# Reordering the first projections, the first chunk's V and the end of the convolution in a hybrid decoder layer

### What does this kernel compute?

```python
# x (1, 8192, 2048) f32, mem (1, 256, 2048) f32
h = rmsnorm(x, norm_g)
(cv_a, cv_b, cv_gate, fq, fk, fv, f_logit, fox_gate, mq, mem_gate) = split(h @ w_in)   # widths 512 x3, 1024 x3, 8, 1024, 512 x2

u = cv_a * sigmoid(cv_b)
u = causal_depthwise_conv(u, conv_w, conv_b)               # 31 taps, 512 channels
u = silu(layernorm(u, conv_ln_g, conv_ln_b))
y_conv = (u @ w_conv_pw) * silu(cv_gate)

logf = log_sigmoid(f_logit + b_f)                          # forgetting attention, causal, 8 heads
y_fox = fox_attention(fq, fk, fv, logf) * silu(fox_gate)

mk, mv = split(rmsnorm(mem, mem_norm_g) @ w_mem_kv)        # 4 heads, 256 memory tokens
y_mem = memory_attention(mq, mk, mv) * silu(mem_gate)

x = x + concat(y_conv, y_fox, y_mem) @ w_out
return rmsnorm(x, final_g)
```

### What does the change do?

- The memory's gain row is no longer spread over the partitions by TensorE and VectorE at the start; it is loaded whole when tile 10 is. ScalarE computes one square root ahead of its first tile.
- The norm of each tile is multiplied out in two halves with a count for each; transposes are slots of half a tile, put between the first norms; the copies of the first four tiles are shared out anew between ScalarE and VectorE.
- The first products: "b" of block 2 is put among those on the first four tiles, and the products on tiles 4 to 7 of blocks 0, 1 and 2 are of 256 columns (`qc` 3 and 4), each behind two tiles. Tile 4's load waits for weight block 1, and blocks 3 and 4 are loaded behind tile 7.
- The convolution's last 24 steps, two each, stand behind the first 12 memory steps; before, the last 14 stood behind the first 7. The LayerNorm's sums move behind step 12.
- The LayerNorm's 1/sqrt is Ln and Exp on ScalarE; before, it was Sqrt on ScalarE and a reciprocal on VectorE.
- V of the first chunk (12 products of 16 matmuls, slots V0) stands between weight blocks 20 and 21, the two halves of the convolution's gate; before, it was the start of the second stage. Between its evictions are the normalising steps U, and beside them the scaling of K's weights.
- The memsets of V cover the columns of ones alone.

The diff, cut to its core:

```diff
@@ -168,6 +168,9 @@
...
+SLOTS[0] = [s for s in SLOTS[0] if s[0] != "V"]
...
@@ -329,7 +332,8 @@
...
-                return t % 2 == 0 or (t, half) == (3, 1)
+
+                return (t, half) in ((1, 1), (2, 0), (2, 1)) if t < 4 else t % 2 == 0
...
@@ -394,36 +398,46 @@
...
-            oslots += [("N", 0), ("N", 1), ("N", 2), ("N", 3), ("T", 0), ("T", 1), ("T", 2), ("T", 3), ("N", 4), ("N", 5)]
...
-            put("b", 0, 0, 0)
-            oslots += [("T", 4), ("N", 6)]
-            put("b", 0, 1, 0)
-            oslots += [("T", 5), ("N", 7)]
-            put("a", 1, 0, 0)
-            oslots += [("T", 6)]
-            put("a", 1, 1, 0)
-            oslots += [("T", 7), ("N", 8)]
-            put("b", 0, 0, 1)
+            def tboth(t):
+                return [("T", t, 0), ("T", t, 1)]
+
+            oslots += [("N", 0), ("T", 0, 0), ("N", 1), ("T", 0, 1), ("N", 2), ("T", 1, 0), ("N", 3), ("T", 1, 1), *tboth(2), *tboth(3)]
+            for t in range(2):
+                put("b", 0, t, 0)
+            oslots += [("N", 4), ("N", 5)]
+            for t in range(2):
+                put("a", 1, t, 0)
+            put("b", 2, 0, 0)
+            oslots += tboth(4)
+            oslots += [("N", 6)]
+            put("b", 2, 1, 0)
+            oslots += tboth(5)
+            oslots += [("N", 7)]
+            for wi, kind in ((0, "b"), (1, "a")):
+                put(kind, wi, 0, 3)
+                put(kind, wi, 1, 3)
+                if wi == 0:
+                    oslots += tboth(6)
+            put("b", 2, 0, 3)
+            oslots += tboth(7)
+            oslots += [("N", 8)]
+            put("b", 2, 1, 3)
+            put("b", 0, 0, 4)
+            put("b", 0, 1, 4)
             oslots += [("N", 9)]
-            put("b", 0, 1, 1)
-            put("a", 1, 0, 1)
-            oslots += [("T", 8)]
-            put("a", 1, 1, 1)
-            oslots += [("T", 9)]
-            put("b", 2, 0, 0)
-            put("b", 2, 0, 1)
+            put("a", 1, 0, 4)
+            put("a", 1, 1, 4)
+            oslots += tboth(8)
+            put("b", 2, 0, 4)
+            oslots += tboth(9)
+            put("b", 2, 1, 4)
             for t in range(2):
                 put("b", 0, t, 2)
             for t in range(2):
                 put("a", 1, t, 2)
-            put("b", 2, 1, 0)
             oslots += [("CV", 0, 6)]
-            put("b", 2, 1, 1)
-            put("b", 2, 0, 2)
-            put("b", 2, 1, 2)
+            for t in range(2):
+                put("b", 2, t, 2)
...
@@ -433,7 +447,7 @@
...
-            oslots += [("T", 10), ("T", 11), ("CV", 16, 110)]
+            oslots += [*tboth(10), *tboth(11), ("CV", 16, 100)]
...
@@ -458,36 +472,41 @@
                 oslots.append(("MP", r))
                 if r % 2 == 1 and r < 15:
                     oslots.append(("MS", r // 2 + 1))
-                if r < 7:
-                    oslots.append(("CV", 110 + 2 * r, 112 + 2 * r))
+                if 100 + 2 * r < 124:
+                    oslots.append(("CV", 100 + 2 * r, min(100 + 2 * (r + 1), 124)))
                 if r == 6:
                     oslots.append(("RS",))
-                if r == 8:
+                if r == 12:
                     oslots += [("LA",), ("LS",)]
-                if r in (9, 11):
+                if r == 13:
                     for qc in range(2):
-                        put("lm" if r == 9 else "lq", None, 0, qc)
-                if r in (13, 14):
-                    oslots.append(("SR", r - 13))
-                if r >= 12:
-                    oslots.append(("FK", fk))
-                    fk += 1
-            for i in range(8):
-                if 1 <= i < 5:
+                        put("lm", None, 0, qc)
+                if r == 15:
+                    for qc in range(2):
+                        put("lq", None, 0, qc)
+            for i in range(4):
+                if i >= 1:
                     for j in (2 * i - 2, 2 * i - 1):
                         put("ymt", None, j, 0)
-                put("g", 20 + i // 4, i // 2 % 2, i % 2)
+                put("g", 20, i // 2 % 2, i % 2)
+                if i < 2:
+                    oslots.append(("SR", i))
+            for j in (6, 7):
+                put("ymt", None, j, 0)
+            for n in range(12):
+                oslots.append(("V0", n // 3, n % 3))
+                if n % 3 < 2:
+                    oslots.append(("U", 2 * (n // 3) + n % 3))
                 oslots.append(("FK", fk))
                 fk += 1
-                if i < 4:
-                    oslots.append(("U", i))
-                if 1 <= i < 5:
-                    oslots.append(("US", i - 1))
+                if n % 3 == 2:
+                    oslots.append(("US", n // 3))
+            for i in range(4, 8):
+                put("g", 21, i // 2 % 2, i % 2)
+                oslots.append(("FK", fk))
+                fk += 1
             for i in range(8):
                 put("pw", None, i // 2, i % 2)
-                if i % 2 == 1:
-                    oslots.append(("FK", fk))
-                    fk += 1
             assert fk == 16
 
...
@@ -547,10 +580,14 @@
             def p2_sync(e):
                 for t in range(NTL):
                     if t >= 4:
-                        e.wait_ge(s_h, t - 3)
+                        e.wait_ge(s_h, 2 * (t - 3))
                     if t == 0:
-                        e.dma_start(out=grow[0][0:1, :], in_=g_rep_d[0:1, :]).then_inc(d_grep, 16)
-                        e.dma_start(out=grow[1][0:1, :], in_=mg_rep_d[0:1, :]).then_inc(d_mg, 16)
+                        e.dma_start(out=grow[0:1, :], in_=g_rep_d[0:1, :]).then_inc(d_grep, 16)
+                    if t == 4:
+                        e.wait_ge(d_wb[1][0], 16)
+                        e.wait_ge(d_wb[1][1], 16)
+                    if t == 10:
+                        e.dma_start(out=mg_rep[:], in_=mg_rep_d).then_inc(d_mg, 16)
                     if t == 1:
                         e.dma_start(out=ident[:], in_=ident_d).then_inc(d_ident, 16)
                     e.dma_start(out=xb[t % 4][:], in_=tile_src(t)).then_inc(d_xb[t % 4], 16)
@@ -587,10 +624,12 @@
                 load_half(0, 0)
                 e.wait_ge(d_xb[3], 16)
                 load_half(0, 1)
-                for wi in range(1, 5):
-                    load(wi)
-                e.wait_ge(s_h, 10)
-                for wi in range(5, 20):
+                load(1)
+                load(2)
+                e.wait_ge(d_xb[3], 32)
+                for wi in range(3, 20):
+                    if wi == 5:
+                        e.wait_ge(s_h, 20)
                     load(wi)
                     if wi == 18:
                         e.wait_ge(s_omm, last_of[16])
...
-                for b in range(2):
-                    e.wait_ge((d_grep, d_mg)[b], 16)
-                    for n in range(4):
-                        if b == 1:
-                            e.wait_ge(s_gbe, n + 1)
-                        e.matmul(out=pmo[n][:], lhsT=ones_f[0:1, :], rhs=grow[b][0:1, n * 512:(n + 1) * 512], start=True, stop=True).then_inc(s_gbm, 1)
...
                 for slot in oslots:
                     if slot[0] == "T":
-                        t = slot[1]
...
-                            inst.then_inc(s_tr, 1)
+                        e.wait_ge(s_h, 2 * t + half + 1)
+                        if t in (2, 3):
+                            e.wait_ge(s_gbe, 4)
+                        elif t > 3:
+                            e.wait_ge(*tr_evac(t - 4 if t < 6 else t - 2, half))
+                        for kk in range(8):
+                            k = half * 8 + kk
+                            inst = e.transpose(out=tbank(t, half)[:, kk, :], in_=hb[t % 4][:, k * 128:(k + 1) * 128], identity=ident[:])
+                        inst.then_inc(s_tr, 1)
                     elif slot[0] == "MS":
                         a = slot[1]
...
+                    elif slot[0] == "V0":
+                        v_waits(e, 0, slot[1], slot[2])
+                        for part in range(8):
+                            v_products(e, 0, slot[1], slot[2], part)
...
-                        elif mi == 0:
-                            e.wait_ge(s_gbe, 8)
-                        if kind == "b" and qc < 2:
-                            e.wait_ge(*tr_evac(4 * qc + 2, 1))
-                            e.wait_ge(*tr_evac(4 * qc + 3, 0))
+                        if kind == "b" and qc == 0:
+                            e.wait_ge(*tr_evac(2, 0))
+                            e.wait_ge(*tr_evac(3, 0))
+                        if kind == "b" and qc in (3, 4):
+                            e.wait_ge(*tr_evac(2 * qc - 2, 1))
+                            e.wait_ge(*tr_evac(2 * qc - 1, 1))
...
-                                    inst = e.matmul(out=pm_[:], lhsT=w_t[:, t, k, :], rhs=hTo[:, k, qc * 512:(qc + 1) * 512],
+                                elif qc != 2:
+                                    lo, hi = span(qc)
```

(151 more changed lines are left out.)

38 lines of the change are left out of this document (11 added, 27 removed).

### Where does the old version spend its time?

One profiled execution on the slowest core, in us unless ns is written; L12 is line 12 of the kernel. 1 busy time (PEld: TensorE's weight loads), 2 busy tenths in 40 slices (PEclk: granted clock), 3 DMA queues, 4 the chain that ended last, 5 costly groups with the idle time before them and its releaser, 6 DMA issues.

```text
span 1631.7 us, 33033 instructions; the slowest of 8 cores (1621.4 to 1631.7 us)
## 1 busy us (share of the span) xinstructions
PE 1601.3 (98%) x10984; PEld 968.8 (59%) x10984; DVE 760.2 (47%) x1825; ACT 935.4 (57%) x1862; POOL 65.1 (4%) x101
## 2 busy tenths in 40 slices
PE   7999999999999999999999999999999999999997
PEld 4565884455656565656565656656565665665443
DVE  5399997522434343334333434343343343343444
ACT  6543343624868686868686867666464654622432
POOL 1001100120000000000000000000000000001000
PEclk9999999999999999999999999999999999999999
DMA  9999965685605060606061524425062351739442
GB/s 244 224 180 210 200 158 91 146 204 138 141 10 134 14 149 14 143 14 149 21 150 22 142 43 114 68 95 130 27 162 47 109 129 44 143 55 210 172 150 83
DMA packets 51572, 190.89 MB, mean 117 GB/s; under 512 B 8018, under 2 KB 12754, under 8 KB 44114
## 3 DMA queue, kind: packets, MB, share of 16 engines
q0 software_dynamic: 13792, 65.54, 25.4%
q1 hardware_dynamic: 33028, 118.51, 23.4%
q10 hardware_dynamic: 4592, 4.72, 0.9%
HBM read 241.70 MB, written 12.58 MB: 156 GB/s over the span
## 4 chain that ended last, share of the span: by engine, by line
PE 86%; DMA 9%; ACT 2%; issue 2%; DVE 1%; POOL 0%; SPq 0%; ACTq 0%; DVEq 0%; POOLq 0%
PE pm L1110 25%; PE pm L1096 23%; PE pmm L712 8%; PE pO L1144 8%; PE pS L1131 7%; PE pm L1162 6%; PE pmm L706 5%; DMA xp<-x_all 4%; DMA wv<-w_out 2%; DMA wb<-w_pack 2%; DMA xp<-w_in 1%; PE pmm L715 1%; DMA xb<-x_own 1%; ACT P L1228 1%; ACT xp L266 1%
## 5 line engine op out<-in xcount | busy, mean ns | idle before, releaser
L1096 PE MATMUL pm<-wv,xT 128*128 128x384 bf16 (+1 forms) x3072 | 515.5, 309 | 0.0
L1110 PE MATMUL pm<-xT,wk 128*128 128x512 bf16 x2048 | 505.8, 379 | 0.0
L1225 ACT ACTIVATE P<-pS,bdg,rstd 128x128 bf16<-128x128 f32 x512 | 233.3, 456 | 279.3 <-PE pS L1131 194.8
L1096 PEld LDWEIGHTS pm<-wv,xT 128*128 128x128 bf16 x3072 | 285.6, 98 | 116.9
L1110 PEld LDWEIGHTS pm<-xT,wk 128*128 128x128 bf16 x2048 | 184.6, 98 | 148.4
L1228 ACT ACTIVATE P<-pS,bnd,rstd 128x384 bf16<-128x384 f32 (+2 forms) x448 | 264.6, 591 | 0.0
L1144 PEld LDWEIGHTS pO<-V,P 128*128 128x128 bf16 x2304 | 189.2, 98 | 121.6 <-issue 7.4
L1144 PE MATMUL pO<-V,P 128*128 128x129 bf16 x2304 | 256.7, 221 | 1.0 <-DVE P L1323 0.7
L1131 PE MATMUL pS<-qT,KT 128*128 128x384 bf16 (+3 forms) x768 | 250.2, 326 | 4.7 <-ACT P L1228 3.9
L1231 ACT ACTIVATE P<-pS,bnd,rstd 128x384 bf16<-128x384 f32 (+2 forms) x256 | 170.0, 672 | 90.4 <-PE pS L1131 78.6
L1262 DVE CAST KT<-pm 128x512 bf16<-128x512 f32 x128 | 88.5, 691 | 234.8 <-PE pm L1110 234.7
(11 more groups left out here) (151 smaller groups left out, 890.0 us busy)
## 6 DMA issues: line engine op xcount, KB each, us to landing
xp<-x_all SPq DMA_DIRECT2D x128, 512.0 KB, 4.9
xT<-x_t POOLq DMA_DIRECT2D x32, 1024.0 KB, 11.7
wb<-w_pack POOLq DMA_DIRECT2D x44, 512.0 KB, 16.1
xp<-w_in SPq DMA_DIRECT2D x32, 512.0 KB, 8.2
xb<-x_own SPq DMA_DIRECT2D x8, 1024.0 KB, 12.7
xo<-x_own SPq DMA_DIRECT2D x8, 1024.0 KB, 6.4
out<-obuf SPq DMA_DIRECT2D x15, 512.0 KB, 2.7
wv<-w_out POOLq DMA_DIRECT2D x8, 512.0 KB, 20.7
```

The lines of the kernel that those rows point to most:

```text
L1096: inst = e.matmul(out=pm[gi % 2][:, 0:w], lhsT=x_[:, k, i * 128:(i + 1) * 128], rhs=wv[:, k, c0:c0 + w], start=(k == 0), stop=(k == 15))
L1110: inst = e.matmul(out=pm[gi % 2][:], lhsT=wk[:, k, h * 128:(h + 1) * 128], rhs=x_[:, k, :], start=(k == 0), stop=(k == 15))
L1225: inst = e.activation(out=P[t % NPB][:, 0:128], in_=pS[t % 2][:, 0:128], func=AF.Exp, bias=bdg[c % 2][:, kt, h:h + 1], scale=r_)
```

### How long did it take before?

| | us |
|---|---|
| time, median of 3 runs | 1633.56 |
| lowest, highest run | 1632.27, 1665.12 |
| profiled execution, span of the slowest core | 1631.7 |
| spans of the 8 cores | 1621.4 to 1631.7 |
| TensorE busy, 10984 products | 1601.3 |
| VectorE busy | 760.2 |
| ScalarE busy | 935.4 |
| GpSimd busy | 65.1 |

### Did it help?

Slower: a run takes 1.7% more time than it did.

The changed kernel is slower. It took 1660.41 us (median of 4 runs, 1657.22 to 1662.06) against 1632.91 us for the kernel before. The ratio is 1.0167, with a 95% interval of 1.0154 to 1.018, so about 27 us more. The forecast was 7.5 us less. Some executions of every kernel here are slow, with a lower clock on one die (1665.12 us among the four of the kernel before); every ratio is of fast runs, against fast runs of the kernel before taken beside them.

A forecast was written before the change was run, and what follows sets the result against it. TensorE, busy 98% of the span at full clock, was taken as the limit, so only its idle or needless stretches could be won: 3.5 + 4 + 1 - 1 = 7.5 us, about 1626 us, 1620 to 1633 in 8 of 10 cases.

The forecast's parts named there:

- a shorter chain of norm and copies brings the first product some 3.5 us forward: Opening: half a norm (1.2 us), about one copy (1.0) and part of the extra copies and waits saved; some 3.5 us.
- the third block's products behind four tiles, and weights ahead of tiles 4 to 7, fill the waits and win 4 us: From 20 to 60 us: some 5 us of later waits for weight blocks and tiles mostly filled; 4 us won.
- a convolution spread over twelve memory steps, and Ln and Exp in place of two reciprocals, win 1 us: Convolution's spread and the exponent replacing two reciprocals of 3.35 us take load off VectorE; worth 1 us.
- the second chunk's data, with half the slack, cost 1 us: Between the convolution's projection and V of the second chunk only 28 us of K products remain; new wait, 1 us mean.
- the strongest way to the other side: Second chunk's load and its pieces' squares come 12 us late, with late weights at the opening: 1637 us; no separate chance.
- The range: Whole kernel's time: 1620 to 1633 us in 8 of 10 cases.
- Two terms of the sum: Opening's shorter chain, 3.5 us, and waits for weight blocks and tiles filled up to 60 us, 4 us.

### Why was the prediction wrong?

**The main cause.** The change made the kernel 1.0167 times as long (1.0154 to 1.018), 1660.41 us and not the 1626 forecast, by two things of about equal size, both in the order of the work. First, the new order of the opening: the first gate product starts 12.8 us later, at 124.8 us and not at 112.0. With the old order of the first products put back and tile 4's added wait for weight block 1 taken out, it started at 112.3 us, though the rest of the opening's change was in. Second, V of the first chunk taken out of the start of the second stage: from the first K product of chunk 0 to that of chunk 1 it takes 83.0 us and not 70.7, because the pieces of x that ScalarE has to sum come late. With V put back it took 70.7 us, and with V in its new place but the pieces of x cut to a quarter of their bytes also 70.7. With both places as before (and no wait), the ratio was 1.0039 (1.0024 to 1.0054).

**That a shorter chain of norm and copies brings the first product some 3.5 us forward: near in the number, by luck.** It came 2.8 us sooner (25.4 against 28.2 us). But without the added wait of tile 4 for weight block 1 the first product came at 27.5 us, only 0.7 sooner than before, waiting for weight block 0. So 2.1 of the 2.8 us came from holding tile 4 back, which the prediction did not count for this start, and not tile 4 but weight block 0 bounded the rest. And a start is not a stretch: by the first gate product TensorE was 12.8 us behind.

**That the third block's products behind four tiles, and weights ahead of tiles 4 to 7, fill the waits and win 4 us: this is the step that failed, in its sign.** In its place the stretch from the first product to the first gate product lost 15.6 us. The prediction read the waits for weight blocks as slack that an earlier weight fills. It did not follow tile 4 through the new order. Three things came of it, each shown:

- Data only changed places. With tile 4 waiting for weight block 1, it was in at 44.65 us, not by 28.48, and TensorE waited 5.93 us for its norm. With that wait alone taken out of the changed kernel nothing was gained (ratio 1.0181, 1.0164 to 1.0198): the weight blocks came late in its place, 5.5 us of waits, and the transposes of tile 4 stood behind five products all the same (51.72 us; 50.30 with the wait). In the kernel before, the wait alone cost a ratio of 1.0141 (1.0125 to 1.0156).
- The list is one for all engines. The copy of tile 5 stands behind the norm of tile 6 in VectorE's queue, that norm behind a square root of ScalarE, and that behind ScalarE's copies of tile 4 and two loads of function tables. With tile 5's slots ahead of that norm (and tile 4's wait out), the first gate product came at 119.7 us, not at 127.1, and a wait of 6.4 us was gone.
- The second block of "b", drawn to the front, no longer stood between the convolution's first steps and the products that VectorE evicts behind them. With all convolution steps begun six later, the first gate product came at 119.2 us, not at 124.8.

The last two make some 13 us, where the old order of the first products as a whole won 14.8 (112.3 us and not 127.1). No run joins the two.

The granted clock took its part: 0.83 in the window from 40 to 60 us, in which TensorE had stood still for 5.93 us, against 1.00 before. A window of 0.83 is a mixture of the clock's two levels, 1.2 and 2.4 GHz.

**That a convolution spread over twelve memory steps, and Ln and Exp in place of two reciprocals, win 1 us: wrong.** TensorE never waited for those reciprocals. It now waits for ScalarE, which has to load tables between the SiLU of the gates and the two functions. From the first gate product to the first K product of chunk 0 the changed kernel took 3.2 us longer than before. In its timeline:

```profile
329.79 1.28 ACT L817 ACT_TABLE_LOAD   x1
331.09 0.72 ACT L817 ACTIVATE rstd<-rstd,cst 128x512 f32<-128x512 f32 x1
...
331.90 0.63 ACT L819 ACTIVATE rstd<-rstd 128x512 f32<-128x512 f32 x1
332.44 1.05 ACT L856 COPY ymT<-pmm 128x512 bf16<-128x512 bf16 x2
333.15 0.38 PE L725 MATMUL pmm<-ident,ymem 128*128 128x128 bf16 x4 [1.30 <-ACT ymT L856]
333.51 1.28 ACT L839 ACT_TABLE_LOAD   x1
```

Each of the two pieces costs a load of 1.28 us ahead of Ln and another for the SiLU behind it, and TensorE waited 1.22 and 1.30 us for the copies in that queue. The Trainium skill, in "ScalarE: Activation LUTs", section "Table sets: the hidden batching unit", says that ln and exp share a set, so that the pair needs one load. This trace agrees: no load stands between 331.09 and 331.90. It is the SiLU on either side that makes two of it. With the opening and V as before, TensorE waited 4.6 us for these copies, where the kernel was 6.2 us longer than the one before. That these waits are what was left over is argued from them; no run puts the reciprocals back, and none tests the spread of the convolution's last steps by itself.

**That the second chunk's data, with half the slack, cost 1 us: right in the place, wrong by a factor of twelve in the size.** This is the second step that failed. The prediction named this as the strongest way to the other side, 12 us late, and then put 1 us into the sum. The measured price was 12.3 us in that stretch. That the two numbers agree is luck: nothing was worked out for the 12. The prediction looked at the load of the transposed x, which was issued 7 us behind the last product of the projection and was in just about in time (TensorE waited 0.7 us for it). What came late were the pieces of x of 512 KB each, for the squares: on the slowest core a load took 13.9 us in the median from issue to landing (11 loads, 380 to 440 us), against 6.4 before (12 loads, 343 to 415 us), beside the same 2 MB in a shorter time. They go through three buffers, and ScalarE takes them in order. With the eight pieces of the second chunk cut to a quarter of their bytes, the stretch took 70.7 us again, while the transposed x landed no sooner. The Trainium skill, in "DMA: Bandwidth & Descriptors", section "Queues, rings and completion order", says that a transfer engine takes turns between the queues that have work, packet by packet. That agrees with pieces that slow down beside a large load on another queue. The waits alone are less than the loss: on the slowest core the stretch took 84.5 us, 13.7 more than the 70.8 of before, of which 8.6 us are waits for ScalarE's exponentials and 0.7 us that for the transposed x. Most of the rest, some 4 us, goes with the clock, which was granted at 0.74 from 420 to 440 us, around stops of TensorE of 2.51 and 6.06 us.

**The range.** It ended at 1633 us, and its upper part had room for one of the two losses being small, not for either being real. Two terms of the sum were gains at places where TensorE waits for data; for neither was it asked which transfer pays for the one drawn ahead.

### What carries over to other kernels?

Where transfers are full, moving a load or a product ahead moves a wait to whatever is loaded in its place. So follow the delayed tile or piece through the new order on every engine, up to the product that needs it, before a gain is written down. Where several engines walk one list in order, a slot put ahead for one engine puts another engine's copy behind a norm or an eviction that has nothing to do with it. And work that fills no gap where it stands may still be what covers the loads of the next stage: 28 us of V products helped to cover 6 MB of loads, and moving them cost 12 us in that stretch though no product was added.

### What did the runs show of the hardware?

With weights loaded almost alone through GpSimd's queue, from 20 to 40 us, the transfer engines showed a share of 1.04 and moved 167 GB/s. (From 20 to 35 us, where that queue was alone, it was 152 GB/s.) Before the change, with tiles on SyncE's queue beside them, the share was 1.00 and they moved 231 GB/s. With the added wait alone taken out of the changed kernel it was 247 GB/s at a share of 1.03. So the added wait took bandwidth from the opening, and a full share of the transfer engines is no measure of the bytes moved. The changed kernel's queues in the first 45 us (queue, kind: packets, MB, share of 16 engines) show the same:

```profile
q0 software_dynamic: 864, 3.15, 47.8%
q1 hardware_dynamic: 1001, 6.32, 45.1%
```

The same share of time moved 3.15 MB on one queue and 6.32 MB on the other.
